# A decoder trunk on eight cores: the order of its first products, of its first loads, and of two pieces of each attention step

## The diff under test

- The sample's projection is split in three. Its latents, their transposes and the query product come first; then the latents of all four tiles of the first prompt strip; then the sample's query transposes; then three prelude parts of the sample's attention; then its convolution inputs and `b` rows. All engines follow the same split.
- The software queue's order is `w_ada`, the latent columns of `w_in`, `w_uq`, `w_ukv`, and last the convolution columns of `w_in`. The queue's program waits for the fifth modulated chunk of the first prompt strip (`h_rdy`) before it issues `w_uq` and what follows.
- The first product no longer waits for the constants. The bias it needs (`badaf`) is loaded second with a semaphore of its own, and the first three chunks of x are loaded ahead of the constants.
- In each step of the prompts' attention, the woven parts come before the values product, and no longer after it.

```diff
@@ -292,7 +292,7 @@
...
-    const_ld, c_ld, wada_ld, bada_ld = (sem(n) for n in ("const_ld", "c_ld", "wada_ld", "bada_ld"))
+    const_ld, c_ld, wada_ld, bada_ld, badaf_ld = (sem(n) for n in ("const_ld", "c_ld", "wada_ld", "bada_ld", "badaf_ld"))
...
-    NCONST = 11
+    NCONST = 10
@@ -339,7 +339,7 @@
...
-        return (("uq", 0), ("cv", 3), ("b", 0), ("b", 1), ("qb", 0), ("b", 2), ("b", 3))
+        return (("uq", 0), ("qb", 0), ("cv", 0), ("cv", 1), ("cv", 2), ("cv", 3), ("b", 0), ("b", 1), ("b", 2), ("b", 3))
@@ -392,6 +392,11 @@
...
+    def until(steps, stage):
+        for y in steps:
+            if y == stage:
+                return
@@ -521,7 +526,7 @@
...
-            for j in range(3):
+            for j in range(3 if p else 0):
                 yield from conv(j)
@@ -564,6 +569,8 @@
...
+                if not p and i in (1, 2):
+                    yield i
@@ -678,12 +685,12 @@
...
+                if k < len(blks):
+                    yield
                 if k >= 2:
                     values(k - 2)
                 if k >= 3 and blks[k - 3] == ((j3 := blks[k - 3][0]), last_block(j3)) and heads[j3][1] == NH - 1:
                     out_transposes(heads[j3][0])
-                if k < len(blks):
-                    yield
@@ -862,16 +869,15 @@
...
-        h.wait_ge(const_ld, 16 * NCONST)
         h.wait_ge(c_silu, 1)
         h.wait_ge(wada_ld, 16 * 8)
         o = open1("af")
         for mc in range(16):
             m = mm(o[:, mc * NV:(mc + 1) * NV], lambda kc: wada[:, kc, mc * 128:(mc + 1) * 128], lambda kc: cTs[:, kc, :], 8)
         filled(m)
+        h.wait_ge(const_ld, 16 * NCONST)
         h.wait_ge(wlat_ld, 16 * 8)
-        for _ in proj(0):
-            pass
+        first = proj(0)
@@ -905,7 +911,16 @@
...
-        weave((y for p in range(1, NS + 1) for y in proj(p)), part, 0, H_PROJ, Y_PROJ)
+        until(first, 1)
+        steps = (y for p in range(1, NS + 1) for y in proj(p))
+        for _ in range(2 * TS):
+            next(steps)
+        until(first, 2)
+        for k in range(PRE):
+            part(k)
+        for _ in first:
+            pass
+        weave(steps, part, PRE, H_PROJ, Y_PROJ - 2 * TS)
@@ -1001,7 +1016,8 @@
...
-            gate(0)
+            if p:
+                gate(0)
...
-            if nt < TS:
-                gate(1)
             yield
-            gate(2)
+            if p:
+                gate(2)
@@ -1617,8 +1644,7 @@
...
-        h.wait_ge(const_ld, 16 * NCONST)
-        h.wait_ge(eps_rdy, 3)
+        h.wait_ge(badaf_ld, 16)
         h.wait_ge(*full("af"))
         after()
         out(add(adaF[:], bank("af")[:, 0:16 * NV].rearrange("p (m v) -> p m v", v=NV), badaf[:].unsqueeze(2).to_broadcast([128, 16, NV])), "af")
@@ -1632,8 +1658,9 @@
             up(mul(rt1[kc % 2][:].rearrange("p a b -> p (a b)")[:, 0:128].rearrange("p (s t) -> p s t", t=T), x, sc))
             after(1)
             up(add(hT[0][:, kc, 0:128].rearrange("p (s t) -> p s t", t=T), rt1[kc % 2][:].rearrange("p a b -> p (a b)")[:, 0:128].rearrange("p (s t) -> p s t", t=T), sh), hs_rdy)
-        for _ in proj(0):
-            pass
+        h.wait_ge(const_ld, 16 * NCONST)
+        h.wait_ge(eps_rdy, 3)
@@ -1793,12 +1829,14 @@
...
-        for kc in range(8):
-            h.dma_start(out=w_in1[:, kc, CONV0:GATE0], in_=wd["w_in"][kc * 128:(kc + 1) * 128, CONV0:GATE0]).then_inc(wcv_ld, 16)
+        h.wait_ge(h_rdy, 8 - NXR)
         for kc in range(3):
             h.dma_start(out=w_uq[:, kc, :], in_=wd["w_uq"][kc * 128:(kc + 1) * 128, :]).then_inc(wuq_ld, 16)
         for kc in range(2):
             h.dma_start(out=w_kv[:, kc, :], in_=wd["w_ukv"][kc * 128:(kc + 1) * 128, :]).then_inc(wkv_ld, 16)
+        for kc in range(8):
+            h.dma_start(out=w_in1[:, kc, CONV0:GATE0], in_=wd["w_in"][kc * 128:(kc + 1) * 128, CONV0:GATE0]).then_inc(wcv_ld, 16)
+        h.wait_ge(const_ld, 16 * NCONST)
         h.wait_ge(eps_rdy, 3)
@@ -1900,19 +1938,21 @@
...
+        h.dma_start(out=badaf[:], in_=badaf_d).then_inc(badaf_ld, 16)
         h.dma_start(out=xsa[:], in_=xsT.rearrange("(k p) n -> p k n", p=128)).then_inc(xs_ld, 16)
-        for o, i in ((ident[:], ident_d), (maskc[:], maskc_d), (maskt[:], maskt_d), (mnew[:], mnew_d), (qgbc[:], qg_d.partition_broadcast(128)),
-                     (gkbc[:, 0:KVL], kvg_d.partition_broadcast(128)), (convw[:], convw_d), (ropep[:], ropep_d), (ropes[:], ropes_d), (badaf[:], badaf_d), (ptT[0:NPG, :], pt_d)):
-            h.dma_start(out=o, in_=i).then_inc(const_ld, 16)
-
...
+        def x_load(p, k0=0, k1=8):
+            for kc in range(k0, k1):
                 c = 8 * (p - 1) + kc
...
-        x_load(1)
+        x_load(1, 0, NXR)
+        for o, i in ((ident[:], ident_d), (maskc[:], maskc_d), (maskt[:], maskt_d), (mnew[:], mnew_d), (qgbc[:], qg_d.partition_broadcast(128)),
+                     (gkbc[:, 0:KVL], kvg_d.partition_broadcast(128)), (convw[:], convw_d), (ropep[:], ropep_d), (ropes[:], ropes_d), (ptT[0:NPG, :], pt_d)):
+            h.dma_start(out=o, in_=i).then_inc(const_ld, 16)
+        x_load(1, NXR)
```

More of the change, by code:

```diff
@@ L1306, in proj @@
                 up(copy(U[:, :, 0:2], U[:, :, SW:SW + 2]))
[L1307 to L1310, removed]
             def tap(j, k):
@@ L1327, in conv_in @@
                     out(mul(Us[:, j, :, 2:2 + T], cg[j % 2][:, 0:n].rearrange("p (s t) -> p s t", t=T), v.rearrange("p (s t) -> p s t", t=T)), "cv", p, j)
-            for j in range(3):
-                if p and j == 2:
+            for j in range(3 if p else 0):
+                if j == 2:
                     tap(0, 0)
@@ L1403, in proj @@
                     yield
+                if not p and i in (1, 2):
+                    yield i
+                if not p and i == 2:
+                    h.wait_ge(us_ld, 16)
+                    after()
+                    up(copy(Us[:, :, :, 0:2], csi[:]))
                 if what == "uq":
@@ L1431, in proj @@
                         tap(3, 0)
-                if what == "cv" and (p == 0 or (p - 1) % NST == NST - 1):
+                if what == "cv" and t == 3 and (p == 0 or (p - 1) % NST == NST - 1):
                     if p > NST:
@@ L1902, in sp_program @@
         h.dma_start(out=cTf[:], in_=cT_d).then_inc(c_ld, 16)
+        h.dma_start(out=badaf[:], in_=badaf_d).then_inc(badaf_ld, 16)
         h.dma_start(out=xsa[:], in_=xsT.rearrange("(k p) n -> p k n", p=128)).then_inc(xs_ld, 16)
-        for o, i in ((ident[:], ident_d), (maskc[:], maskc_d), (maskt[:], maskt_d), (mnew[:], mnew_d), (qgbc[:], qg_d.partition_broadcast(128)),
-                     (gkbc[:, 0:KVL], kvg_d.partition_broadcast(128)), (convw[:], convw_d), (ropep[:], ropep_d), (ropes[:], ropes_d), (badaf[:], badaf_d), (ptT[0:NPG, :], pt_d)):
-            h.dma_start(out=o, in_=i).then_inc(const_ld, 16)
-        def x_load(p):
-            for kc in range(8):
+        def x_load(p, k0=0, k1=8):
+            for kc in range(k0, k1):
                 c = 8 * (p - 1) + kc
```

## The program it belongs to

```python
# one layer; D_MODEL 1024, 8 heads, Q_LORA 384, KV_LORA 256, QK_ROPE 32, CONV_DIM 512
ada = silu(c) @ w_ada + b_ada                    # 6 rows of 1024: shift, scale, gate, ...
h = x * (1 + ada[1]) + ada[0]
z = h @ w_in
q_lat, kv_lat, kr, conv_in, gates = split(z, [384, 640, 672, 2208])
q = rms_norm(q_lat) @ w_uq                       # 8 heads of 64 + 32
c_kv = rms_norm(kv_lat); k_rope = apply_rope(kr)
b_g, c_g, v_c = split(conv_in, 3); u = c_g * v_c # u goes through a convolution of width 3
o = attention(q, c_kv, k_rope, w_ukv)            # prompt: causal; sample: over the paged cache
y_a = o @ w_oa; y_c = (b_g * conv3(u)) @ w_oc
mix = (sigmoid(g_a) * y_a + sigmoid(g_c) * y_c) @ w_o
x = layer_norm(ALPHA * x + g1 * mix)             # then a SwiGLU feed-forward with its own norm
```

## Where the time went without the edit

| | |
|---|---|
| time before, median of 3 | 3353.04 us (3348.85 to 3675.72) |
| profiled execution, its own time | 3353.0 us |
| its span (slowest core; all cores 3317.0 to 3351.5) | 3351.5 us |
| PE (TensorE) busy | 2914.5 us, 87% |
| DVE (VectorE) busy | 1958.5 us, 58% |
| ACT (ScalarE) busy | 1344.1 us, 40% |
| POOL (GpSimd) busy | 516.3 us, 15% |
| chain that ended last | PE 70%, issue 10%, DVE 10%, DMA 6%, ACT 3% |
| PE busy from 0 to 100 us | 20.6 us |
| DMA engines' share, 10 to 100 us | 1.00 to 1.07 |
| PE busy from 2300 us to the end | 1028.18 of 1051.00 us |

### Its profile

The page is one execution under the profiler, slowest core; times in us unless marked ns, Lnnn a source line. Parts: engine busy times, 40 slices in busy tenths (PEclk is TensorE's granted clock), DMA queues, the critical chain, the costliest instruction groups (busy, mean ns, idle before and its releaser), DMA issues.

```text
span 3351.5 us, 74457 instructions; the slowest of 8 cores (3317.0 to 3351.5 us)
## 1 busy us (share of the span) xinstructions
PE 2914.5 (87%) x24824; PEld 1648.3 (49%) x24824; DVE 1958.5 (58%) x3474; ACT 1344.1 (40%) x2026; POOL 516.3 (15%) x468
## 2 busy tenths in 40 slices
PE   1888888888678788888888888889999999999997
PEld 0555555555355555454555555444444444444444
DVE  0666676666676666557667666543555555455444
ACT  1454454444355444444555454332232332332321
POOL 3011111111212211111011010031120220210300
PEclk8999999999899899999999999989999999999999
DMA  9789997887986996587345353348344244253253
GB/s 168 136 160 168 163 172 160 159 155 133 212 146 110 166 122 112 87 155 137 73 83 107 65 112 74 73 145 215 120 146 151 104 167 146 75 189 125 86 192 117
DMA packets 166442, 451.10 MB, mean 135 GB/s; under 512 B 25795, under 2 KB 78275, under 8 KB 148779
## 3 DMA queue, kind: packets, MB, share of 16 engines
q0 software_dynamic: 75616, 196.37, 36.9%
q1 hardware_dynamic: 90463, 249.97, 24.5%
HBM read 578.28 MB, written 74.96 MB: 195 GB/s over the span
## 4 chain that ended last, share of the span: by engine, by line
PE 70%; issue 10%; DVE 10%; DMA 6%; ACT 3%; DVEq 1%; SPq 0%; ACTq 0%; POOL 0%; another core or an unknown queue 0%; POOLq 0%
PE ps_pair L489 38%; PE ps_pair L859 9%; PE ps_pair L709 5%; DMA sb_Xb<-pool,sb_ptT 3%; PE ps_pair L745 3%; PE ps_one L771 2%; PE ps_pair L623 2%; PE ps_pair L599 2%; DVE sb_smx L1548 2%; PE ps_one L639 1%; PE ps_one L760 1%; DVE sb_TG L1533 1%; DMA sb_ptT<-pt 1%; PE ps_pair L502 1%; PE ps_pair L750 1%
## 5 line engine op out<-in xcount | busy, mean ns | idle before, releaser
L489 PE MATMUL ps_pair<-sb_h2Tb,sb_w_fs 128*128 128x512 bf16 (+1 forms) x3040 | 630.9, 370 | 7.7 <-DVE sb_aT L1262 3.4
L1840 POOL DMA_INDIRECT sb_Xb<-pool,sb_ptT x256 | 243.0, 949 | 1662.2 <-PE ps_pair L599 485.8
L489 PEld LDWEIGHTS ps_pair<-sb_h2Tb,sb_w_fs 128*128 128x128 bf16 x3040 | 290.7, 99 | 342.8 <-issue 16.7
L1449 DVE TENSOR_REDUCE sb_mx<-ps_pair 128x1 f32<-128x512 f32 (+2 forms) x576 | 331.6, 617 | 71.0 <-PE ps_pair L599 46.1
L1125 ACT ACTIVATE sb_Ps<-ps_pair,sb_sm_n 128x1024 bf16<-128x1024 f32 (+1 forms) x136 | 145.4, 1069 | 516.3 <-DVE sb_sm_n L1550 291.6
L1136 ACT COPY sb_XT<-ps_pair 128x1024 bf16<-128x1024 bf16 x256 | 259.1, 1013 | 208.7 <-PE ps_pair L709 156.8
L709 PE MATMUL ps_pair<-sb_ident,sb_Xb 128*128 128x128 bf16 x4096 | 284.6, 224 | 66.6 <-ACT sb_Ps L1125 25.9
L1095 ACT ACTIVATE sb_PTb<-ps_pair 128x1024 bf16<-128x1024 f32 x320 | 286.6, 898 | 95.4 <-PE ps_pair L623 48.9
L859 PE MATMUL ps_pair<-sb_w_f,sb_aT 128*128 128x512 bf16 x1452 | 318.8, 379 | 0.1
L1262 DVE TENSOR_TENSOR sb_aT<-sb_SIL,ps_pair 128x512 bf16<-128x512 f32 (+1 forms) x198 | 127.0, 643 | 325.0 <-ACT sb_SIL L1229 321.4
L709 PEld LDWEIGHTS ps_pair<-sb_ident,sb_Xb 128*128 128x128 bf16 x4096 | 249.8, 100 | 96.6 <-issue 80.6
(11 more groups left out here) (208 smaller groups left out, 4136.4 us busy)
## 6 DMA issues: line engine op xcount, KB each, us to landing
sb_w_fs<-w_d SPq DMA_DIRECT2D x95, 1024.0 KB, 6.0
sb_xr<-xpT SPq DMA_DIRECT2D x64, 256.0 KB
sb_R<-xp SPq DMA_DIRECT2D x32, 512.0 KB, 4.5
yp<-sb_R SPq DMA_DIRECT2D x32, 512.0 KB, 4.9
w_d<-w_ff POOLq DMA_DIRECT2D x22, 512.0 KB
hT_d<-sb_hT SPq DMA_DIRECT2D x8, 1024.0 KB
sb_wq<-w_ada POOLq DMA_DIRECT2D x32, 256.0 KB
sb_hT<-hT_d SPq DMA_DIRECT2D x8, 1024.0 KB
```

The costliest lines, as they stand in the source:

```text
L489: m = h.matmul(o, lhs(kc), rhs(kc), start=kc == 0, stop=kc == KC - 1)
L1449: out(h.tensor_reduce(out=x[:, t, d:d + 1], in_=src[:, 0:w], axis=AX.X, op=ALU.max), "mx", j, t, d)
L1840: h.indirect_dma_start(out=Xb[m % NXB][:, :], out_offset=None, in_=pool_d[g][:, :], in_offset=bass.IndirectOffsetOnAxis(ap=ptT[0:NPG, 2 * ...
```

## Timing with the edit

The kernel now needs 1.5% less time.

| | before | after |
|---|---|---|
| median time, us | 3353.04 (3 runs), 3397.62 with a fourth of 3442.2 us | 3306.13 (3292.97 to 3317.94) |
| ratio, runs paired | 1 | 0.9846, 95% interval 0.9801 to 0.9890 |
| profiled execution: its own time / span, us | 3353.0 / 3351.5 | 3315.8 / 3314.3 |
| median span of the 8 cores, us | 3339.7 | 3290.9 |
| PE busy, us | 2914.5 | 2894.1 |

The kernel is about 1.5% faster, some 51 us (37 to 67 by the interval). The slowest core gained 37 us in the profiled executions, the median core 49.

The account below looks back on a forecast made before the run. It saw full DMA engines with PE waiting for weights in the first 100 us, PE 80 to 90% busy in attention, and PE-bound work after. 3353 - 8 (start) - 3 (attention) = 3342 us, range 3322 to 3362.

Parts of the forecast that it names:

- the changed start: First 100 us, with DMA engines full and PE waiting for weights: the reordered work and loads gain together 8 us.
- Start: fill the gap with the prompt's latents, 7 us: PE's 23.02 us wait for convolution weights: four tiles of latents, 10.4 us of work, fill it; 10.4 - 3 = about 7.
- the hold of the software queue: Software queue at the start: it runs dry while waiting for the fifth modulated chunk, an estimated 1 us of loss.
- the convolution weights landing at about 85 us: Start's loads: the convolution weights now come behind w_ukv, so land at about 85 us in place of 82.8.
- First product, 1 us: Start: it waited for the page table, but w_ada can't have come much earlier through the full engines; 1 us gained.
- Attention, 3 us net: Attention: gate and maximum products' waits (17.9 and 7.9 us in 800) shrink, page transposes may wait more; 3 us net.
- The forecast's way to a slower kernel: Attention: PE meets unfinished ACT and DVE work, 0.1 us in some 320 steps costs 32, giving 3377 us; over 2% slower: 0.02.
- The page transposes' wait for ACT: Attention: the page transposes (12.6 us of waits in 800) come sooner after their own step's work and may wait more.

## Afterwards

### Why the prediction was right on the direction and too small

The forecast was 3342 us, 11 us faster; measured were 3306.13 us and a ratio of 0.9846. The direction was right; the time lies below the range of 3322 to 3362 us.

The main cause of the gain is the order of the attention steps: it carries 31 us when it is the only thing changed (ratio 0.9908), and was forecast at 3. The second cause is the changed start, forecast at 8 us: it carries 19 us by the times when it is the only thing changed (0.9944), and attention starts 24 us sooner (858.8 to 834.5 us).

**Start: fill the gap with the prompt's latents, 7 us.** The size seems to fit: with the split, the loads and the hold in place but the woven sample parts back in their old places, attention started at 851.7 us, 7.1 us sooner than before. But the match is in part luck. The sum behind it took the hold of the software queue as a loss, and without the hold filling the gap brought nothing: the split, the new order of the weights and the moved parts together then started attention at 853.2 us, some 10 us later than the moved parts alone in the old kernel (842.8). The forecast also had the convolution weights landing at about 85 us; with the new loads alone PE waited for them until 90.40. And the fourth tile of latents didn't slip in freely: in core 0 it waited 6.49 us for DVE, which waited for the store of the sample's latents.

**What was missed at the start: the woven parts move too.** Of the start's steps this one failed first: the forecast put it at nothing. The new code takes eight yields of the first strip out of the weave and spreads 237 parts over 232 yields; nearly every part then falls one to five yields later against the projection's steps. That alone, in the old kernel, made attention start 16 us sooner (842.8 us; 11 us by the four cores of one die alone), and put back in the changed kernel it cost 17 us. PE's wait for the normalised latents `nT`, 6.9 us in the mean of the cores from the first strip to attention, fell to 0.5, and that for DVE's convolution input `U` from 26.7 to 19.3. Shown is that the displacement does it; whether a smaller one or another phase would do as well was not tried. In the times of the slowest core this gain isn't shown: it is 10 us and 5 us in the two comparisons, both within their intervals.

**The hold of the software queue, forecast as 1 us of loss.** Wrong in sign. The hold lets the queue issue the later weights only when five chunks of x are modulated. DMA's share falls for some 10 us only (0.68 and 0.74 from 50 to 55 and 55 to 60 us, 1.09 and 1.06 without the hold), and in that time the last chunks of x come without the weights beside them: the last one was modulated at 60.56 us in place of 75.43, and at 69.78 without the hold. Without it attention started 19 us later, by two waits of PE (means of the eight cores): the one for the sample's normalised latents grew from 6.1 to 12.2 us, as ACT makes them behind the last chunk of x, and the one ahead of the fourth tile's latents from 4.2 to 17.0 us, as DVE waited for the store of the sample's latents, which shares the DMA engines with the weights. The forecast asked when the bytes of the convolution weights land and not which transfers ACT's and DVE's chains need first. On the queues of different engines the Trainium skill says, in "Trainium Kernel Development and Optimization", Key Constraints, that DMAs issued from SP, ACT and POOL all run on the same 16 DMA engines and interleave; the trace agrees, since ACT waited 3.0 to 4.8 us for each of the last three chunks of x (SP's) beside the weights (POOL's), and 0.3 to 2.3 us with the weights held. The new loads with their hold, but without the split, gained nothing (ratio 1.0016): PE then waited 29.89 us for the late convolution weights.

**First product, 1 us.** It starts 4.5 us sooner (40.58 us), but the sample's latents behind it only 0.6 us (55.00, before 55.63), since they wait for their own weights. The term was mis-sized for the product and about right for what follows it.

**Attention, 3 us net.** This is the term that was most mis-sized, by a factor of 7 to 10: the stretch from the first to the last scores product is 22.5 us shorter in the changed kernel, 31.6 us with the attention order alone. The direction was right, and so was the thought that some waits shrink and others grow, but the forecast counted waits alone. Between the changed kernel with the old attention order and with the new one the stretch shortens by 20 us in the mean of the eight cores, and only 6 to 7 of them are waits: the turned row maxima's fell from 25.0 to 15.2 us, the scores products' from 16.1 to 9.1 and the gate products' from 43.2 to 38.1, while those inside the woven parts grew. The other 13 us are PE's busy time for the same products (1077 to 1064 us). Part of that is the clock: the time lost to a granted clock under 1 (one minus the mean granted clock, times the length) in this stretch is 43 to 45 us in the mean of the cores in three kernels with the old order (the one before, the one with only the start changed and the one with only the new loads), and 33 to 37 us in all four with the new. PE drops from 2.4 to 1.2 GHz less often: 20 to 21 times in this stretch in the three, 14 to 16 times in the four, in the mean of the cores. Of short pauses between groups of matrix products the Trainium skill says, in "TensorE: Matmul & The Clock Gate", A second HAM failure mode: psum-queue depth-cycling, that in a kernel which cycles through PSUM banks they come often enough to make the clock swing between its two levels; these means agree that fewer waits go with fewer swings. Which pause cost which fall wasn't shown.

**The forecast's way to a slower kernel: parts ahead of the values product meet unfinished work, 0.1 us at each of 320 steps, 32 us.** It came in small part. The products inside the woven parts do meet unfinished work more often: PE's wait ahead of the sample's scores went from 7.3 to 11.7 us and ahead of the transposes of its weights from 11.5 to 14.4 (means of the cores), 7 us together or 0.02 us a step. The page transposes' wait for ACT, which the forecast feared for, went from 12.6 to 13.5 us in 800 us. The fall of the other waits outweighs it.

What stays open: about 5 us of the median core's gain lie behind attention (from the first feed-forward product on, 1086.4 us before and 1081.5 after, means of the cores). Nothing there was changed, and no experiment was made on it; in the four kernels with only the start, only the loads, no hold or the parts put back it took 1082 to 1085 us.

### What to carry to other kernels

When work is taken out of a woven sequence, everything woven behind it shifts too; look at the shift by itself before crediting the move. When two queues fill the same DMA engines, ask which transfers the next chains need, stores that free a buffer among them, and try holding the other queue for the few us that they take; and see to it that the program can use what comes early. Work that waits for nobody, here the values product, did best right behind work that starts the other engines and right ahead of the products that need their answers.

### What the runs showed of the hardware

With fewer pauses of PE the same matrix products took less busy time too: with nothing but the attention order changed, 12 of 26 us in core 0 and 13 of 20 in the mean of the cores, with fewer falls of the granted clock beside it. And holding the software queue back for some 10 us made the other queue's transfers faster: the last chunks of x, 256 KB each, were modulated every 5 to 6 us beside its weights and every 2 to 3 us without them, and a 128 KB store took 17.2 us with the queue held, where without the hold DVE waited for it until 28 us after its issue.
